# Output projection of a hybrid encoder layer: exact f32 products replaced by two rounded passes, folded last

## The chip, the cores and the metric

One Trainium2 chip, all 8 cores, each with 64 of the 512 tokens (its "own" tokens). The metric is the time in device microseconds of the slowest core for one execution of the program. On a core the trace tells of TensorE (PE, its weight loads PEld), VectorE (DVE), ScalarE (ACT), GpSimd (POOL) and SyncE's DMA queue (SPq).

## The reference, cut to what matters

```python
h = layer_norm(x, ln0_g, ln0_b)
proj = h @ w_in                                   # q, k, v and the Hyena columns
attn = windowed_gqa(q, k, v, rel_bias, sink)      # (512, 1024)
hyo = hyena(hy, ...)      # twice: z = gate * (fft convolution of z), (512, 1024)
mix = group_rms_norm(concat([attn, hyo]), mix_norm_g)    # groups of 128 columns
h = layer_norm(alpha * h + mix @ w_out, ln1_g, ln1_b)
ffn = peer(h, wq, subkeys, U, V)                  # 128 expert rows per token
h = layer_norm(alpha * h + ffn, ln2_g, ln2_b)
```

All in float32, d_model 2048. The change touches the Hyena half of `mix @ w_out` and the work around it.

## The kernel before, in words

Three stages follow each other. The first makes the filters' spectra, the second the input projection, the attention and, near its end, the attention half of the output projection. That half stays in `attn_halves` as two halves of 64 rows, to be added by a product with the constant `fold`. Already in the second stage a product with high and low parts is used: a weight is rounded (`float32r`, made by ScalarE's Copy), the rest of it is the difference weight minus rounded weight (made by VectorE or POOL), and the tokens' high and low parts lie side by side as 128 columns, so that two rounded passes and a fold give the product.

The third stage, `mixing_and_experts_stage`, is the one that the change touches. Its order of work is written out by hand, engine by engine, with semaphores.

The two long convolutions (`LongConvs`) are cut into 16 pieces m, 8 for each order. For each: PE transforms (`piece`), ScalarE keeps the even half (`keep_even`), VectorE folds and multiplies by the spectrum (`multiply`, in a ring of four places for the products), POOL adds the products up to the output spectrum (`combine`, three operations; the last piece's is VectorE's). `back` transforms the first order's four column blocks back, and VectorE gates them. For the second order only the own 64 tokens are transformed back, in two parts c of 512 columns (`Mixing.back`, "own"): ScalarE keeps the part, PE turns it, VectorE gates it (`gate`), ScalarE squares it, PE sums the squares by group (`sums`), ScalarE takes the root, and VectorE takes the reciprocal, multiplies and applies the gain (`normalise`), which lets `mix_ready` go up. Lists of steps set the order: `STEPS` for PE, `READS` for VectorE.

The Hyena half of the output projection is eight row blocks k of `w_out` (128 rows each, 1 MB), each with four quarters q of 512 columns, one accumulator bank for each quarter. Before, these were exact f32 products. `attention` began the sums with the fold of `attn_halves`, `product` added blocks 0 to 3 (part 0 of the own tokens), `last_products` blocks 4 to 7 quarter by quarter. `out_ready` counts the quarters that are done. `SecondNorm` takes their statistics, centres, turns, and `Routing` multiplies the tokens by `peer_wq` (16 blocks of 1 MB; the first four as two rounded passes, `first_chunk`, with `split_high` and `split_low`), scores the keys and picks the experts. Then POOL gathers expert rows, two rows of 8 KB per token at a time, 60 times and a few smaller ones, and VectorE multiplies and adds them.

SyncE issues all loads in one queue: the spectra for each piece, the blocks of `w_out` and `wq` between them, each as its place comes free. POOL's queue holds its combinations, then one low part of `wq` (`split_low` 0; the others are VectorE's, between the statistics), then the gathers.

## Time and profile before

| | |
|---|---|
| median of 3 runs | 1034.31 us (1030.65, 1034.31, 1059.5) |
| profiled execution, own time | 1028.55 us |
| its span on the slowest core (core 1) | 1025.9 us |
| spans of the cores | 1012.1 to 1025.9 us |
| busy PE, DVE, ACT, POOL | 623.3, 687.1, 275.5, 235.2 us |
| DMA, mean over the span | 232 GB/s |

Times in the trace are microseconds from the start of the span of core 1. A line L1603 is line 1603 of the kernel before; helpers give many operations one line, so that the tile's name tells them apart. An exact f32 product shows as two records for each instruction. A PE clock of 1.00 is 2.4 GHz, 0.50 is 1.2 GHz.

### The profile page before, as it was taken

The numbers are of one execution on the slowest core, as the hardware profiler recorded it, in microseconds if no ns is written. First come the engines' busy times: TensorE is split into PE (matmuls) and PEld (weight loads), VectorE is DVE, ScalarE is ACT, GpSimd is POOL, SyncE is SP. The second block draws the span as 40 slices with busy tenths as digits, with TensorE's granted clock in tenths as the row PEclk, the third lists the DMA queues.
The fourth block names the chain that finished last, engine by engine and source line by source line (L and its number), as shares of the span: only waits on it lengthen the run. The fifth ranks groups of instructions, "written<-read, shape, count | busy, mean of one in ns | idle before, by whom it ended". The sixth has DMA issues, their size and how long they took to land.

```text
span 1025.9 us, 9558 instructions; the slowest of 8 cores (1012.1 to 1025.9 us)
## 1 busy us (share of the span) xinstructions
PE 623.3 (61%) x2702; PEld 468.2 (46%) x2702; DVE 687.1 (67%) x960; ACT 275.5 (27%) x503; POOL 235.2 (23%) x181
## 2 busy tenths in 40 slices
PE   5898889999999999999999996800000000000004
PEld 3676679888778777878874562200000000000002
DVE  4888845454443556558566554897779878977876
ACT  1677615343333444320010332120002001100000
POOL 2466530000000000036443101232113211424320
PEclk9999989999999999988899998955555555555556
DMA  8636256634434435658233599999999999999995
GB/s 212 166 132 209 105 173 205 183 128 142 138 123 149 126 109 176 202 194 281 103 125 126 183 297 328 346 335 340 346 338 347 344 339 352 343 344 350 338 346 177
DMA packets 40967, 238.52 MB, mean 232 GB/s; under 512 B 5449, under 2 KB 10889, under 8 KB 28628
## 3 DMA queue, kind: packets, MB, share of 16 engines
q0 software_dynamic: 9968, 134.22, 38.0%
q1 hardware_dynamic: 30948, 103.70, 32.2%
q8 instruction: 22, 0.36, 0.1%
q14 instruction: 29, 0.24, 0.1%
HBM read 227.95 MB, written 9.96 MB: 232 GB/s over the span
## 4 chain that ended last, share of the span: by engine, by line
DMA 27%; PE 16%; DVE 7%; issue 5%; ACT 0%; DVEq 0%; POOLq 0%; ACTq 0%
DMA expert_pair_work<-peer_uv,picks 11%; DMA expert_pair_w_out<-peer_uv,picks 7%; DMA expert_pair_v<-peer_uv,picks 6%; PE mixing_acc L1251 6%; DVE expert_sums L1942 3%; PE mixing_acc L1262 3%; DMA expert_pair_x<-peer_uv,picks 3%; PE mixing_acc L1415 2%; PE mixing_acc L1625 1%; PE mixing_acc L1355 1%; PE mixing_acc L244 0%; PE mixing_acc L1616 0%; PE mixing_acc L1532 0%; PE mixing_acc L1617 0%; PE mixing_acc L1977 0%
## 5 line engine op out<-in xcount | busy, mean ns | idle before, releaser
L244 PE MATMUL mixing_acc<-ones_sb 128*128 128x128 f32 x60 | 8.7, 299 | 323.8 <-DVE expert_sums L1942 323.8
L244 PEld LDWEIGHTS mixing_acc<-ones_sb 128*128 128x128 f32 x60 | 8.1, 210 | 324.8 <-issue 324.7
L889 PE MATMUL in_acc<-h0T_split,in_w_split 128*128 128x512 f32 (+1 forms) x320 | 125.6, 393 | 7.5 <-DVE in_w_split L146 4.1
L890 PE MATMUL in_acc<-h0T_split,in_w_split 128*128 128x512 f32 (+1 forms) x320 | 125.4, 392 | 0.0
L891 PE MATMUL in_acc<-h0T_split,in_w_split 128*128 128x512 f32 (+1 forms) x320 | 125.3, 392 | 0.0
L146 DVE TENSOR_TENSOR in_w_split<-raw_weights,in_w_split 128x1024 fp32r<-128x1024 f32 x86 | 101.7, 1222 | 34.3 <-ACT in_w_split L140 34.2
L1309 POOL TENSOR_TENSOR products<-products,imaginary_part 128x512 f32<-128x512 f32 x15 | 19.1, 1271 | 350.7 <-DVE products L1290 350.7
L140 ACT ACTIVATE in_w_split<-raw_weights 128x1024 fp32r<-128x1024 f32 x88 | 89.1, 1053 | 27.3 <-DMA raw_weights<-w_in 24.8
L1892 DVE SCALAR_TENSOR_TENSOR expert_pair_work<-expert_pair_work,h 128x2048 f32<-128x2048 f32 x27 | 61.9, 2293 | 34.8 <-DMA expert_pair_work<-peer_uv,picks 34.8
L1916 ACT ACTIVATE expert_weights<-expert_dots 128x1 f32<-128x1 f32 x60 | 12.2, 203 | 271.7 <-DVE expert_pair_work L1892 125.1
L889 PEld LDWEIGHTS in_acc<-h0T_split,in_w_split 128*128 128x128 f32 x320 | 64.4, 201 | 20.3 <-issue 9.3
L891 PEld LDWEIGHTS in_acc<-h0T_split,in_w_split 128*128 128x128 f32 x320 | 64.5, 202 | 10.6
L890 PEld LDWEIGHTS in_acc<-h0T_split,in_w_split 128*128 128x128 f32 x320 | 64.4, 201 | 10.6
L1031 DVE TENSOR_TENSOR edges<-edge_taps,in_acc 128x7 f32<-128x7 f32 x16 | 2.6, 163 | 97.5 <-ACT conv L1122 97.5
L1251 PE MATMUL mixing_acc<-v_tok,dft 128*128 128x256 f32 x256 | 66.0, 424 | 1.1 <-PEq L768 1.1
L520 PE MATMUL filter_spectrum_acc<-taps_sum_difference,filter_dft 128*128 128x256 f32 x256 | 61.2, 386 | 8.7 <-DVE spectrum_piece L620 7.6
L1850 POOL DMA_INDIRECT expert_pair_work<-peer_uv,picks x27 | 37.4, 1385 | 120.1 <-DVE expert_sums L1942 112.6
L1942 DVE SCALAR_TENSOR_TENSOR expert_sums<-expert_pair_work,expert_weights,expert_sums 128x2048 f32<-128x2048 f32 x27 | 63.4, 2348 | 0.8 <-ACT expert_weights L1919 0.8
L1251 PEld LDWEIGHTS mixing_acc<-v_tok,dft 128*128 128x128 f32 x256 | 54.8, 215 | 11.4 <-issue 2.1
L520 PEld LDWEIGHTS filter_spectrum_acc<-taps_sum_difference,filter_dft 128*128 128x128 f32 x256 | 47.3, 191 | 18.1 <-issue 12.2
L1892 DVE SCALAR_TENSOR_TENSOR expert_pair_w_out<-expert_pair_w_out,h 128x2048 f32<-128x2048 f32 x16 | 36.6, 2290 | 16.3 <-DMA expert_pair_w_out<-peer_uv,picks 16.1
L1122 ACT ACTIVATE conv<-in_acc,tap_bias,taps 128x512 f32<-128x512 f32 x16 | 12.4, 778 | 110.9 <-PE in_acc L891 110.9
(326 smaller groups left out, 1337.9 us busy)
## 6 DMA issues: line engine op xcount, KB each, us to landing
raw_weights<-w_in SPq DMA_DIRECT2D x88, 512.0 KB, 5.3
spectra<-spectrum_piece SPq DMA_DIRECT2D x16, 512.0 KB, 3.1
filter_spectrum<-spectra SPq DMA_DIRECT2D x16, 512.0 KB, 4.7
h<-x SPq DMA_DIRECT2D x4, 1024.0 KB, 12.6
w_out_rows<-w_out SPq DMA_DIRECT2D x4, 1024.0 KB, 8.2
wq_in_Y<-peer_wq SPq DMA_DIRECT2D x4, 1024.0 KB, 10.8
wq_in_w_out<-peer_wq SPq DMA_DIRECT2D x4, 1024.0 KB, 10.7
w_pairs<-f_w SPq DMA_DIRECT2D x8, 256.0 KB, 7.1
```

Source lines behind the costliest of these rows:

```text
L140: act.activation(self.part(i, 0), self.raw[:, i % RAW, :], ACT.Copy).then_inc(self.hi_ready, 1)
L146: engine.tensor_tensor(self.part(i, 1), self.raw[:, i % RAW, :], self.part(i, 0).bitcast(F32), ALU.subtract).then_inc(self.lo_ready[i % 2], 1)
L520: mm = pe.matmul(piece_ps[:, i % 2, par, part * UNIT:(part + 1) * UNIT], dft[:, 2 * par + x, at:at + P], sums[:, u % 2, part, 2 * par + x, :],
L889: pe.matmul(out, hi, xs[:, 0, k, 0:cols], start=k == 0, stop=False)
L890: pe.matmul(out, hi, xs[:, 1, k, 0:cols], start=False, stop=False)
L891: mm = pe.matmul(out, lo, xs[:, 0, k, 0:cols], start=False, stop=k == KC - 1)
L1251: mm = pe.matmul(out[:, q, :], self.dft[:, 2 * par + x, part * 2 * P + j * P:part * 2 * P + (j + 1) * P], self.z_tok[:, 2 * par + x, self. ...
L1262: mm = pe.matmul(out[:, b, :], self.idft[:, f, b * P:(b + 1) * P], self.Y[:, c, f % 2, f // 2, b // 2, :], start=f == 0, stop=f == 3)
L1415: return pe.matmul(self.out(q), self.mix[:, k, :, :].rearrange("p h t -> p (h t)"), self.w[k][:, q * 512:(q + 1) * 512], start=False, stop ...
L1850: pool.indirect_dma_start(self.place(n).rearrange("p x c -> p (x c)"), None, a["peer_uv"], bass.IndirectOffsetOnAxis(self.routing.picks[:, ...
L1892: return dve.scalar_tensor_tensor(row, row, 1.0, self.h1[:, :], ALU.mult, ALU.mult, accum_out=self.dots[:, n:n + 1]).then_inc(self.dotted, 1)
L1942: dve.scalar_tensor_tensor(sums, self.place(n)[:, 1, :], self.weights[:, n:n + 1], sums, ALU.mult, ALU.add).then_inc(self.summed, 1)
```

## The change

- `Mixing`: each block k of `w_out` is rounded by ScalarE (`high`) and its rest is made by POOL (`low`), in place of the raw block; the normalised tokens are kept as a rounded and a rest half side by side (`mix`, now `float32r`). Each block and quarter is then two rounded passes.
- The attention half is no longer the start of the sums. When a quarter's rows are multiplied, VectorE adds the quarter of `attn_halves` to them (`sum_halves`), and a product with `fold` (`fold`) ends the quarter, and lets `out_ready` go up.
- The own back transform of part 0 stands behind piece 15, not behind piece 12; its turn, sums, gate and normalisation stand behind the last piece too. The own back transform of part 1 stands ahead of product 0, not behind product 1.
- The ring of VectorE's products has three places for four.
- The low parts of the first four blocks of `wq` are all POOL's.
- The loads: the order of `w_out` and `wq` in SyncE's queue changes with the places in which they lie, as the diff shows.

```diff
-    STEPS += [("piece", 12), ("own", 0), ("piece", 13), ("piece", 14), ("piece", 15)]
+    STEPS += [("piece", 12), ("piece", 13), ("piece", 14), ("piece", 15), ("own", 0)]
+    RING = 3
...
     def normalise(self, dve, link, c):
         self.norm.normalise(dve, link, self.groups(c), c)
-        dve.tensor_tensor(self.mix[:, 4 * c:4 * c + 4, :, :], self.groups(c).unsqueeze(2).to_broadcast(shape),
-                          self.gain[...].to_broadcast(shape), ALU.mult
+        link(dve.tensor_tensor(groups, groups, gain, ALU.mult))
+        link(dve.tensor_copy(self.mix[:, ks, 0, :], groups))
+        dve.tensor_tensor(self.mix[:, ks, 1, :], groups, self.mix[:, ks, 0, :].bitcast(F32), ALU.subtract
                           ).then_inc(self.mix_ready, 1)
...
+    def high(self, act, k):
+        act.wait_ge(self.landed[k], 16)
+        if k in (4, 5):
+            act.wait_ge(self.back_ready, 1)
+        if k in (6, 7):
+            act.wait_ge(self.convs.multiplied, 2 * LongConvs.NP)
+        act.activation(self.w_hi[k], self.w[k], ACT.Copy).then_inc(self.split_hi, 1)
+    def low(self, pool, k):
+        pool.wait_ge(self.split_hi, k + 1)
+        pool.tensor_tensor(self.w_lo[k], self.w[k], self.w_hi[k].bitcast(F32), ALU.subtract).then_inc(self.split_lo, 1)
+    def rows_product(self, pe, k, q):
+        both = self.mix[:, k, :, :].rearrange("p h t -> p (h t)")
+        pe.matmul(self.out(q), both, self.w_hi[k][:, q, :], start=k == 0, stop=False)
+        return pe.matmul(self.out(q), both, self.w_lo[k][:, q, :], start=False, stop=k == HC - 1)
...
+    def fold(self, pe, q):
+        pe.wait_ge(self.halves_summed, q + 1)
+        pe.matmul(self.out(q), self.consts["fold"][:, :], self.attn_halves[:, q, :], start=True, stop=True
+                  ).then_inc(self.out_ready, 1)
     def last_products(self, pe):
         pe.wait_ge(self.mix_ready, 2)
+        for k in range(HC // 2, HC - 2):
+            self.product(pe, k)
         for q in range(4):
-            for k in range(HC // 2, HC):
+            for k in (HC - 2, HC - 1):
                 if q == 0:
-                    pe.wait_ge(self.landed[k], 16)
+                    pe.wait_ge(self.split_lo, k + 1)
                 mm = self.rows_product(pe, k, q)
-            mm.then_inc(self.out_ready, 1)
+            mm.then_inc(self.rows_done, 1)
+            if q >= 1:
+                self.fold(pe, q - 1)
+        self.fold(pe, 3)
+    def sum_halves(self, dve, q):
+        dve.wait_ge(self.rows_done, q + 1)
+        dve.tensor_tensor(self.attn_halves[:, q, :], self.attn_halves[:, q, :], self.out(q), ALU.add
+                          ).then_inc(self.halves_summed, 1)
...
 # SyncE
-                if m < 10:
+                if m < 8:
                     load_w_out(m - 4)
-                if m == 11:
-                    load_wq(4)
             sp.wait_ge(convs.gated, 16)
             second.load_params(sp, a)
-            load_w_out(6)
+            load_w_out(4)
             sp.wait_ge(convs.u_ready, LongConvs.NP + 4)
-            load_wq(8)
+            load_w_out(5)
             sp.wait_ge(convs.u_ready, 2 * LongConvs.NP)
-            load_w_out(7)
-            load_wq(9)
-            sp.wait_ge(convs.multiplied, 2 * LongConvs.NP)
-            load_wq(11)
+            load_w_out(6, 7)
             sp.wait_ge(mixing.back_ready, 2)
-            load_wq(0, 1, 2, 3)
+            load_wq(0, 1)
+            sp.wait_ge(convs.y_ready, 2 * LongConvs.NP)
+            for k, tiles in enumerate(((2,), (3,), (4,), (5, 6))):
+                sp.wait_ge(mixing.product_done, k + 1)
+                load_wq(*tiles)
+            sp.wait_ge(mixing.out_ready, 4)
+            load_wq(7)
             routing.load(sp, a)
-            sp.wait_ge(mixing.out_ready, 4)
-            load_wq(5, 6, 7)
+            load_wq(8, 9, 11)
...
 # TensorE, behind the steps
-            mixing.attention(pe)
+            mixing.turn(pe, 0)
+            mixing.norm.sums(pe, mixing.sums(0), consts["ones"], 0)
+            mixing.back(pe, 1)
             mixing.product(pe, 0)
+            mixing.turn(pe, 1)
             mixing.product(pe, 1)
-            mixing.back(pe, 1)
-            mixing.product(pe, 2, (0,))
-            mixing.turn(pe, 1)
-            mixing.product(pe, 2, (1,))
             mixing.norm.sums(pe, mixing.sums(1), consts["ones"], 1)
-            mixing.product(pe, 2, (2, 3))
+            mixing.product(pe, 2)
...
 # ScalarE
                 convs.keep_even(act, m)
+                if m in (5, 7, 9, 11):
+                    mixing.high(act, (m - 5) // 2)
+            mixing.keep(act, 0)
+            mixing.high(act, 4)
+            mixing.norm.square(act, mixing.groups(0), 0)
+            mixing.norm.root(act, mixing.sums(0), 0)
+            mixing.high(act, 5)
+            mixing.high(act, 6)
             mixing.keep(act, 1)
             mixing.norm.square(act, mixing.groups(1), 1)
             mixing.norm.root(act, mixing.sums(1), 1)
+            mixing.high(act, 7)
...
 # VectorE, behind the last piece
+            mixing.gate(dve, 0)
             dve.wait_ge(convs.y_ready, 2 * LongConvs.NP - 1)
             convs.combine(dve, 2 * LongConvs.NP - 1)
+            mixing.normalise(dve, link, 0)
             mixing.gate(dve, 1)
             mixing.normalise(dve, link, 1)
...
 # POOL
                 convs.combine(pool, m)
-            routing.split_low(pool, 0)
+                if m in (5, 7, 9, 11):
+                    mixing.low(pool, (m - 5) // 2)
+            for k in range(4, HC):
+                mixing.low(pool, k)
+            for j in range(4):
+                routing.split_low(pool, j)
```

## Rows read from the trace of the kernel before

**Rows 1.** Busy time by stage: stretch; busy us (instructions) by engine; PE clock, DMA share, GB/s.

```profile
680.00:1000.00 320.00, 0.00 (x0) 0.00 (x0) 260.25 (x250) 31.49 (x111) 88.01 (x58) 0.50 1.00 345
```

**Rows 2.** The chain of waits, 500 to 640 us: start, us, what.

```profile
554.27 0.69 DVE products L1309
...
556.57 5.34 PE mixing_acc L1355 x16
...
563.46 0.44 DVE mixT L1383
...
565.26 21.31 PE mixing_acc L1415 x44
```

**Rows 3.** Timeline of VectorE: start, us, operation, count, [idle before, releaser].

```profile
535.88 0.42 DVE L1383 TENSOR_TENSOR mixT<-mixing_acc,x 128x256 f32<-128x256 f32 x1 [3.69 <-PE mixing_acc L1376]
...
540.90 1.75 DVE L195 RECIPROCAL hyena_norm_rms<-hyena_norm_rms 128x256 f32<-128x256 f32 x1
...
544.96 0.68 DVE L1276 TENSOR_TENSOR mixing_acc<-input_even,mixing_acc 128x512 f32<-128x512 f32 x1
...
549.61 0.69 DVE L1276 TENSOR_TENSOR mixing_acc<-input_even,mixing_acc 128x512 f32<-128x512 f32 x1
...
565.99 1.75 DVE L195 RECIPROCAL hyena_norm_rms<-hyena_norm_rms 128x256 f32<-128x256 f32 x1 [2.11 <-ACT hyena_norm_rms L190]
...
568.38 0.69 DVE L1391 TENSOR_TENSOR mix_twice<-mixT,group_gain 128x512 f32<-128x512 f32 x1
```

**Rows 4.** Timeline of PE: a piece, eight exact output products, two rounded `wq` passes.

```profile
531.66 3.72 PE L1251 MATMUL mixing_acc<-v_tok,dft 128*128 128x256 f32 x16
...
547.28 7.37 PE L1415 MATMUL mixing_acc<-w_out_rows,mix_twice 128*128 128x512 f32 x16
...
598.12 0.39 PE L1616 MATMUL mixing_acc<-wq_hi,h_turned_parts 128*128 128x512 f32 x1
598.35 0.39 PE L1617 MATMUL mixing_acc<-wq_lo,h_turned_parts 128*128 128x512 f32 x1
```

**Rows 5.** Timelines of POOL and VectorE in the same stretch, 541 to 580 us.

```profile
541.81 1.27 POOL L1316 TENSOR_TENSOR output_spectrum<-products 128x512 f32<-128x512 f32 x1 [0.20 <-POOL products L1309]
...
570.53 4.53 POOL L1603 TENSOR_TENSOR wq_lo<-wq_in_Y,wq_hi 128x2048 fp32r<-128x2048 f32 x1 [17.45 <-ACT wq_hi L1598]
...
543.46 1.57 DVE L1391 TENSOR_TENSOR mix_twice<-mixT,group_gain 128x512 f32<-128x512 f32 x1
...
573.77 3.44 DVE L1603 TENSOR_TENSOR wq_lo<-wq_in_Y,wq_hi 128x2048 fp32r<-128x2048 f32 x1 [4.70 <-ACT wq_hi L1598]
...
577.74 2.27 DVE L1603 TENSOR_TENSOR wq_lo<-wq_in_Y,wq_hi 128x2048 fp32r<-128x2048 f32 x1
```

**Rows 6.** Timelines of POOL and VectorE in the first stage, 76 to 84 us.

```profile
78.87 1.27 POOL L644 TENSOR_TENSOR w_lo<-w_sum_difference,w_hi 128x512 fp32r<-128x512 f32 x1 [1.04 <-ACT w_hi L678]
80.09 1.73 POOL L630 TENSOR_TENSOR h0T_split<-norm_y,h0T_split 128x512 fp32r<-128x512 f32 x1
...
78.97 1.71 DVE L597 TENSOR_TENSOR abs_taps<-abs_taps,taps_sum_difference 128x512 f32<-128x512 f32 x1
80.79 1.59 DVE L598 SCALAR_TENSOR_TENSOR abs_taps<-taps_sum_difference,abs_taps 128x512 f32<-128x512 f32 x1
```

**Rows 7.** Timeline of ScalarE: second root, and the first rounding of a `wq` block.

```profile
565.41 0.47 ACT L190 ACTIVATE hyena_norm_rms<-mixing_acc,hyena_norm_eps 128x256 f32<-128x256 f32 x1 [0.97 <-PE mixing_acc L182]
568.48 1.91 ACT L1598 ACTIVATE wq_hi<-wq_in_Y 128x2048 fp32r<-128x2048 f32 x1 [2.59 <-DMA wq_in_Y<-peer_wq]
```

**Rows 8.** Timeline of SyncE's queue: issue of the first four `wq` blocks.

```profile
561.98 3.03 SPq L2121 DMA_DIRECT2D wq_in_Y<-peer_wq  x4
```

**Rows 9.** Timeline of PE, four small products behind a long and a short idle time.

```profile
630.17 0.66 PE L1644 MATMUL mixing_acc<-ident_sb,query_rows 64*128 64x64 f32 x4 [7.88 <-ACT query_rows L1666]
...
648.24 0.43 PE L1644 MATMUL mixing_acc<-ident_sb,query_rows 64*128 64x64 f32 x4 [0.89 <-ACT query_rows L1666]
```

**Rows 10.** Busy time by stage, the four us behind that idle time.

```profile
630.00:634.00 4.00, 3.15 (x14) 1.87 (x15) 2.13 (x1) 0.80 (x3) 0.00 (x0) 0.50 0.96 319
```

More of the change, by code:

```diff
@@ L1348, in back @@
         if c == 1:
[L1350 removed]
+            pe.wait_ge(self.convs.re_ready, 2 * LongConvs.NP)
         pe.wait_ge(self.convs.y_ready, LongConvs.NP + 4 * c + 4)
@@ L1462, in load_params, with statistics, vector_first @@
         sp.dma_start(self.cols[:, :, :], a["ln1_cols"]).then_inc(self.cols_landed, 16)
-    def vector_first(self, dve, link, between):
+    def statistics(self, dve, q):
+        dve.wait_ge(self.mixing.out_ready, q + 1)
+        return self.norm.quarter(dve, q, self.mixing.out(q))
+    def vector_first(self, dve, link):
         for q in range(4):
-            between(q)
-            dve.wait_ge(self.mixing.out_ready, q + 1)
-            last = self.norm.quarter(dve, q, self.mixing.out(q))
-        link(last)
+            self.mixing.sum_halves(dve, q)
+            if q >= 1:
+                self.statistics(dve, q - 1)
+        link(self.statistics(dve, 3))
         self.norm.variance(dve)
@@ L2116, in load_w_out @@
                 for k in ks:
-                    sp.dma_start(w_out[k], a["w_out"][k]).then_inc(mixing.landed[k], 16)
+                    sp.dma_start(w_out[k], quarters(a["w_out"][k])).then_inc(mixing.landed[k], 16)
             def load_wq(*ns):
```

104 lines of the change are left out of this document (52 added, 52 removed).

## The prediction

> **What bounds the kernel now.** I read the busy times by stage first, then the chain of waits between 500 and 640 us, then the timeline of each engine there. From 680 to 1000 us the DMA share is 1.00 at 345 GB/s with PE idle [rows 1]: the gathers of expert rows bound the last 400 us, and whatever moves the first picks moves the end by the same amount. The picks are reached by one chain [rows 2]. PE's pieces hold it until 535 us, then VectorE (gate, products of pieces 13 to 15, and in between the first normalisation), then VectorE's own last combination (554.27 to 556.5), the own back transform (556.57, 5.34 us), turn, gate, sums and second normalisation, and then 21.31 us of output products in a row. The last of the four quarters is ready there, at 586.6. I measure the change by when `out_ready` 4 comes; behind it nothing of the computation changes.
>
> **What the change takes off.** (a) VectorE no longer stands 3.69 us for the turned own part after piece 12, nor runs gate, reciprocal, two products and the next piece's start between pieces 13 and 15: piece 15 began at 549.61, and starting from 532.2 at the spacing of undisturbed pieces (4.65 us, 544.96 to 549.61) it now begins at 541.5 [rows 3]. Piece 15 ends its products at 546.2, the gate takes 0.4, and the last combination (2.15 us) would end at 548.8 instead of 556.4: 7.6 us. PE keeps up: three pieces of 3.7 us [rows 4] behind 526.2 (where own part 0 began before; the next piece, at 531.66, followed it) and the own part behind them end at 542.3 to 543.5. (b) An exact f32 product of 512 columns costs 0.92 us (16 records, that is 8 instructions, in 7.37 us) and 0.97 over the last stretch of 22; a rounded pass comes every 0.23 us [rows 2, 4]. A row block of a quarter is two passes, 0.46. Behind the second `mix_ready` stood 17.5 us (569.07 to 586.6 [rows 2, 3]): the rest of block 3 and 16 products. Now: blocks 4 and 5, 16 passes, 3.7; blocks 6 and 7, 16 passes, 3.7, with two folds (exact, 0.93 each) among them, 1.9; then the last sum of halves on VectorE 0.8 and the last fold 1.0. That makes 11.1: 6.4 us off. Blocks 0 to 3 hide behind the normalisations.
>
> **What it adds in plain work.** Product 0 (8 passes, 1.85) now stands between own back and turn where 1.05 stood, and product 1 ahead of the sums: by PE's order own back's end to the sums' end goes from 3.4 to 4.9, +1.5. The second normalisation has two more links (gain, rounded copy and difference for one product): 3.08 becomes 3.9, +0.8. The ring of three products costs nothing: piece m now waits for combination m-3, done 7 us or more before in every case (a combination ends some 4 us behind its piece's products, pieces are at least 4.65 apart); POOL's low parts of blocks 0 to 3 (4.53 each [rows 5]) fall behind combinations 5, 7, 9 and 11, delay combinations 6 and 7 by 4, and nobody waits for these in that time; ScalarE's 1.91 fits in its idle 3 to 12 us. SP issues the eight `w_out` blocks as before, but blocks 4, 8, 9 and 11 of `wq`, 4 MB, are moved from before 554 us to behind the products and `out_ready`. Of these 5 blocks (7 to 11) instead of 4 lie between `out_ready` 4 and the last four loads; a block is 3.1 to 3.3 us, and the window of 15 us holds nearly five. The first gather queues behind them: 0 to 3.1 us later, I take 1.
>
> **What it adds in waits: the ports of VectorE and POOL.** POOL now runs eight differences of 128x2048 in a row where it ran one, right beside the critical work of VectorE. The trace shows what an operation of VectorE with two SBUF inputs does then. The 128x512 one takes 0.69 alone [rows 2], 1.71 and 1.59 beside POOL, and POOL's takes 1.73 instead of 1.27: they go in turns, one whole instruction each [rows 6]. At 543.46 it is the same (1.57 for 0.69). POOL's 4.53 us stretched VectorE's 2.27 us difference to 3.44: it made way only when POOL had ended [rows 5]. VectorE's operations with one input in PSUM (the fold of pieces 14 and 15, 0.68 and 0.69) and the reciprocal within SBUF (1.75 beside POOL's 541.81 and alone) are not held [rows 3, 5]. So every two-input operation of VectorE waits for the running 4.53 us difference, as long as POOL has the next one ready.
> First place, the last combination (three such operations). ScalarE keeps own part 0 at 543.4, its high part 4 ends by 545.3 to 546.1, POOL starts low part 4 there, just before VectorE comes at 546.6. VectorE's first operation ends at about 551; high part 5 is ready 4.4 us after the gate's start (gate to root's end 2.4, from 563.46 to 565.88, then 1.91 [rows 2, 7]), 550.6, so low part 5 goes between the first and second operation and low part 6 between second and third. The spectrum is ready at 561.0 instead of 548.8, +12.2 (if low part 5 comes 0.2 late, two turns only, +7.4). Own back starts 4.5 us later than before.
> Second place, the second normalisation. High part 7 ends and the reciprocal ends at the same moment (1.91 against 1.75 and two gaps behind the root [rows 3, 7]); the slowest of eight cores counts, so I let POOL come first. Low part 7 ahead of the product, the `wq` difference 0 ahead of the gain, 1 ahead of the last subtraction: 16.85 us from the root instead of 3.85, +13.0. With VectorE first it is +8.5. The copy has one input; by the nearest row (the reciprocal) it is not held. The `wq` blocks have landed by then: issued at own back's end, first landing 6.5 us later (561.98 to 568.48 [rows 7, 8]), the root ends 5.5 behind it.
> The Trainium skill, "SBUF — State Buffer", section "Who interferes with whom", says that a one-input fp32 copy within SBUF can also take both ports and so contends. By that the copy waits one more turn and the sum is 4.8 us longer, by the reciprocal's row it is not; no copy of this kind runs beside POOL in this trace.
> Third, PE's clock. After 7.88 us of idleness four small products took 0.66 instead of 0.43 [rows 9], and the granted clock was 0.50, that is 1.2 GHz, over 4 us of work [rows 10]. PE will stand 13 us before own back and 13 again before block 4: 2 us each, +4 (bounds 0 and 4).
>
> **Sum.** -7.6 +12.2 +1.5 +0.8 +13.0 -6.4 +4 +1 = +18.5; against the profiled execution's own 1028.55 that is 1047. The fastest run shown lies 2.1 above it, the median 5.8; I forecast 1049. A measurement of this kernel can tell 2% (20.7 us, so 1013.6 and 1055) from no change.
>
> **Rivals.** (1) VectorE is not held on the critical operations, say because POOL's parts start later or the engines share: then only (a), (b), +1.5 and +0.8 count, -11.7, no cold clock; the 16 MB of `wq` between 554 and the picks just fill the DMA engines and give 1 or 2 back: 1028.55-10+2 = 1021. It decides at 546.6: VectorE's three combination operations 0.7 us each in a row. For it: only short waits are seen before. Against: five cases above, none otherwise. Chance 0.13. (2) The lock bites in one place, or each time a turn less (7.4 instead of 12.2, 8.5 instead of 13.0, one cold start): 1030 to 1040, chance 0.2. (3) Slower beyond 2%: the rounded copy is held too, or a further turn falls in the second normalisation. The place is the four operations behind the second root; the price is one more POOL instruction and VectorE's own, 4.8, which with a carried-over DMA block of 2 more gives 1049+6.8 = 1056. It decides when POOL has `wq` difference 2 ready (18 us behind own back's end) before VectorE's last subtraction. For it: the copy, unlike every operation seen unheld but the reciprocal, has input and output in SBUF and runs at more than the reciprocal's pace; against it: that reciprocal [rows 3, 5]. Chance 0.17. The rule of the Trainium skill's page "SBUF — State Buffer" named above is this rival's. (4) Passes rounded but as dear as exact ones: against it the rows of `wq`, 0.23 [rows 4]; below 0.03, in the tails.
>
> **Numbers.** My forecast, both places held, 1040 to 1055: 0.5. Range: it leaves out rival 1 and the end of rival 3: 1028 to 1058. Slower by over 2%: rival 3 and the upper end of the main case, 0.23. Faster by over 2% would need 9 us more than rival 1 gives: 0.02. Within 2%: 0.75.
>
> **What would show it.** VectorE's combination behind piece 15: operations of up to 4.5 us each, spectrum near 561, not 549. Own back start near 561. Second normalisation: product, gain and subtraction 3 to 5 us each in the timeline. POOL without gaps. Passes 0.23 apart, output products behind `mix_ready` in 11 to 13 us. PE clock 0.50 at own back's start. Last: first gather about 18 us later, the stretch behind as long as before. If own back starts by 550, the first place is wrong; if the gathers' stretch shortens, the DMA term is.

## The result, and the profile after

| | before | after |
|---|---|---|
| median of 10 runs | 1031.5 us (1029.88 to 1066.02) | 1049.18 us (1045.42 to 1076.15) |
| ratio, 95% interval | | 1.0164 [1.0141, 1.0186] |
| profiled execution, own time | 1028.55 us | 1043.66 us |
| its span, slowest core (core 1 in both) | 1025.9 us | 1042.1 us |
| busy DVE, POOL | 687.1, 235.2 us | 710.6, 281.7 us |

The kernel after is slower by 1.6%, which by the 2% bound is no change and by the interval of its ratio is a real loss of 17 us. Every ratio here compares only executions in which no die ran at a lower clock than the other.

In the fences of this section lines are those of the kernel after (L1389 is the gate, L196 the product of the normalisation); in an experiment's fence they are those of its own kernel. First the timeline of VectorE on core 1: start, us, line, operation, count, and in brackets the idle time before and what ended it.

```profile
544.93 0.42 DVE L1389 TENSOR_TENSOR mixT<-mixing_acc,x 128x256 f32<-128x256 f32 x1
545.26 0.68 DVE L1311 TENSOR_TENSOR products<-products,imaginary_part 128x512 f32<-128x512 f32 x1
546.12 4.74 DVE L1318 TENSOR_TENSOR output_spectrum<-products 128x512 f32<-128x512 f32 x1 [0.17 <-DVE products L1311]
550.79 4.98 DVE L1319 TENSOR_TENSOR output_spectrum<-products 128x512 f32<-128x512 f32 x1
...
561.05 0.29 DVE L1399 CAST mix_split<-mixT 128x256 fp32r<-128x256 f32 x1
...
568.74 1.75 DVE L195 RECIPROCAL hyena_norm_rms<-hyena_norm_rms 128x256 f32<-128x256 f32 x1 [2.69 <-ACT hyena_norm_rms L190]
570.60 4.80 DVE L196 TENSOR_TENSOR mixT<-mixT,hyena_norm_rms 128x256 f32<-128x256 f32 x1
575.51 4.54 DVE L1398 TENSOR_TENSOR mixT<-mixT,group_gain 128x256 f32<-128x256 f32 x1
580.16 4.41 DVE L1399 CAST mix_split<-mixT 128x256 fp32r<-128x256 f32 x1
584.67 4.53 DVE L1400 TENSOR_TENSOR mix_split<-mixT,mix_split 128x256 fp32r<-128x256 f32 x1
...
603.21 0.70 DVE L219 BATCH_NORM_STATS2 norm_stats<-mixing_acc 128x6 f32<-128x512 f32 x1 [0.48 <-PE mixing_acc L1439]
```

The gate stands at 544.9, so the last combination comes 9 us earlier than before [rows 2]. VectorE gives nearly all of it back: two of its three operations take 4.7 and 5.0 us, and the spectrum is ready at 555.8 where it was at 556.4. Behind the second reciprocal four operations last 18.3 us together, among them the rounded copy (CAST) with 4.41 us, which took 0.29 at 561.05 with POOL idle. The product of the first normalisation is held too (557.53, 2.88 us for 0.43, beside POOL's difference that ends at 560.13), but it costs nothing: its tokens are ready at 561.86, and PE is in the own back transform until 563.10. Now POOL's timeline in the same stretch.

```profile
545.50 4.81 POOL L1415 TENSOR_TENSOR w_out_lo_x<-w_out_rows_x,w_out_hi_Y 128x2048 fp32r<-128x2048 f32 x1 [1.77 <-ACT w_out_hi_Y L1410]
550.28 4.94 POOL L1415 TENSOR_TENSOR w_out_lo_v<-w_out_rows_v,w_out_hi_Y 128x2048 fp32r<-128x2048 f32 x1
555.18 4.95 POOL L1415 TENSOR_TENSOR w_out_lo_v<-w_out_rows_v,w_out_hi_G 128x2048 fp32r<-128x2048 f32 x1
570.59 4.53 POOL L1415 TENSOR_TENSOR w_out_lo_dft<-w_out_rows_dft,w_out_hi_G 128x2048 fp32r<-128x2048 f32 x1 [10.46 <-ACT w_out_hi_G L1410]
575.09 9.33 POOL L1642 TENSOR_TENSOR wq_lo_Y<-wq_in_Y,wq_hi 128x2048 fp32r<-128x2048 f32 x2
584.37 9.23 POOL L1642 TENSOR_TENSOR wq_lo_work<-wq_in_work,wq_hi 128x2048 fp32r<-128x2048 f32 x2
...
630.27 1.11 POOL L1889 DMA_INDIRECT expert_pair_x<-peer_uv,picks  x1 [36.66 <-DVE picks L1787]
```

Each long operation of VectorE ends 0.3 to 0.6 us behind a difference of POOL: 550.86 behind 550.31, 555.77 behind 555.22, 575.40 behind 575.12. Only L1311 escaped, since it began 0.24 us ahead of POOL's first difference. In the second normalisation POOL's low part 7 begins at 570.59 and VectorE's product at 570.60: POOL came first, as forecast. But POOL does not work without gaps, as the prediction's list of signs has it: it stands 10.46 us ahead of that low part. PE's timeline shows the two cold starts.

```profile
537.50 5.37 PE L1361 MATMUL mixing_acc<-output_spectrum,idft 128*32 128x512 f32 x16
...
555.91 7.19 PE L1361 MATMUL mixing_acc<-output_spectrum,idft 128*32 128x512 f32 x16 [8.75 <-DVE output_spectrum L1319]
...
589.45 0.76 PE L1420 MATMUL mixing_acc<-w_out_hi_Y,mix_split 128*128 128x512 f32 x1 [17.77 <-DVE mix_split L1400]
590.01 0.63 PE L1421 MATMUL mixing_acc<-w_out_lo_x,mix_split 128*128 128x512 f32 x1
590.44 0.63 PE L1420 MATMUL mixing_acc<-w_out_hi_Y,mix_split 128*128 128x512 f32 x1
...
593.85 0.39 PE L1420 MATMUL mixing_acc<-w_out_hi_Y,mix_split 128*128 128x512 f32 x1
```

And the stretches of that time: us; busy us (instructions) of PE, PEld, DVE, ACT, POOL; granted clock, DMA share, GB/s.

```profile
556.00:560.00 4.00, 4.00 (x8) 0.85 (x10) 3.90 (x2) 0.00 (x0) 4.00 (x1) 0.54 0.00 0
...
590.00:594.00 4.00, 4.00 (x11) 3.12 (x10) 0.00 (x0) 0.00 (x0) 3.60 (x1) 0.52 0.02 4
594.00:598.00 4.00, 3.96 (x18) 2.78 (x16) 1.36 (x2) 0.00 (x0) 0.00 (x0) 1.00 0.00 0
```

The same own back transform takes 5.37 us at full clock and 7.19 us behind 8.75 us of idleness. Behind 17.77 us of idleness ten passes come 0.43 us apart before they come 0.23 apart. The last quarter's statistics start at 603.21, where they stood near 586.7 before. From there everything is 16 us later, up to the first gather (630.27, before 614.06) and the end of the span (+16.2).

The place of the gate in the span differs by 20 us and more between cores and executions of the same kernel, as the pieces ahead of it start and run at different times. In what follows each core is therefore measured from its own gate of part 0 to the start of its last quarter's statistics. In the profiled run after that is 57.0 to 59.9 us, and how many of the three combination operations are held differs by core: one on cores 0, 2 and 6, two on the others. All four of the second normalisation are held on every core. Before, the gate stood elsewhere, so piece 12 (its first operation on VectorE) is the common mark: from there to the last statistics it was 59.3 to 61.3 us on the eight cores before, and from there to the new gate it is 18.7 to 19.1 after. The difference, 40.6 us on core 1 and up to 42.7 on the others, some 42, is what the new order has to beat.

### The profile page after: what moved, and what is told of

Its sections match the earlier page's. It is cut to its first block, busy times and chain, and to the rows that moved or that the text cites. A ratio compares the mean times of both kernels' runs of the same rounds, so it can differ in the third digit from the quotient of the medians.

```text
span 1042.1 us, 9615 instructions; the slowest of 8 cores (1030.5 to 1042.1 us)
## 1 busy us (share of the span) xinstructions
PE 614.3 (59%) x2702; PEld 469.4 (45%) x2702; DVE 710.6 (68%) x965; ACT 290.1 (28%) x511; POOL 281.7 (27%) x192
## 4 chain that ended last, share of the span: by engine, by line
DMA 29%; PE 15%; DVE 8%; issue 4%; ACT 0%; DVEq 0%; POOLq 0%; ACTq 0%
DMA expert_pair_work<-peer_uv,picks 14%; DMA expert_pair_w_out<-peer_uv,picks 7%; DMA expert_pair_x<-peer_uv,picks 6%; PE mixing_acc L1253 5%; PE mixing_acc L1264 3%; DMA expert_pair_v<-peer_uv,picks 3%; DVE expert_sums L1981 3%; PE mixing_acc L1664 1%; PE mixing_acc L1420 1%; PE mixing_acc L1361 1%; PE mixing_acc L1421 1%; DVE output_spectrum L1319 0%; DVE mixT L196 0%; DVE mixT L1398 0%; DVE mix_split L1400 0%
## 5 line engine op out<-in xcount | busy, mean ns | idle before, releaser
L889 PE MATMUL in_acc<-h0T_split,in_w_split 128*128 128x512 f32 (+1 forms) x320 | 123.6, 386 | 7.4 <-DVE in_w_split L146 4.4
L891 PE MATMUL in_acc<-h0T_split,in_w_split 128*128 128x512 f32 (+1 forms) x320 | 123.3, 385 | 0.0
L890 PE MATMUL in_acc<-h0T_split,in_w_split 128*128 128x512 f32 (+1 forms) x320 | 123.2, 385 | 0.0
L1311 POOL TENSOR_TENSOR products<-products,imaginary_part 128x512 f32<-128x512 f32 x15 | 19.1, 1272 | 322.0 <-DVE products L1292 322.0
L140 ACT ACTIVATE in_w_split<-raw_weights 128x1024 fp32r<-128x1024 f32 x88 | 89.0, 1054 | 27.4 <-DMA raw_weights<-w_in 25.1
L1955 ACT ACTIVATE expert_weights<-expert_dots 128x1 f32<-128x1 f32 x60 | 12.2, 204 | 270.8 <-DVE expert_pair_work L1931 123.6
L889 PEld LDWEIGHTS in_acc<-h0T_split,in_w_split 128*128 128x128 f32 x320 | 63.0, 197 | 20.4 <-issue 9.6
L891 PEld LDWEIGHTS in_acc<-h0T_split,in_w_split 128*128 128x128 f32 x320 | 63.1, 197 | 10.4
L890 PEld LDWEIGHTS in_acc<-h0T_split,in_w_split 128*128 128x128 f32 x320 | 63.0, 197 | 10.4
L520 PEld LDWEIGHTS filter_spectrum_acc<-taps_sum_difference,filter_dft 128*128 128x128 f32 x256 | 48.3, 195 | 17.4 <-issue 11.2
```

Source lines behind the costliest of these rows:

```text
L140: act.activation(self.part(i, 0), self.raw[:, i % RAW, :], ACT.Copy).then_inc(self.hi_ready, 1)
L520: mm = pe.matmul(piece_ps[:, i % 2, par, part * UNIT:(part + 1) * UNIT], dft[:, 2 * par + x, at:at + P], sums[:, u % 2, part, 2 * par + x, :],
L889: pe.matmul(out, hi, xs[:, 0, k, 0:cols], start=k == 0, stop=False)
L890: pe.matmul(out, hi, xs[:, 1, k, 0:cols], start=False, stop=False)
L891: mm = pe.matmul(out, lo, xs[:, 0, k, 0:cols], start=False, stop=k == KC - 1)
L1311: engine.tensor_tensor(im, im, self.im_part[:, m % self.RING, :, :], ALU.add).then_inc(self.im_ready, 1)
```

## The experiments

The theory: an operation of VectorE with two inputs in SBUF (and, as it now seems, the copy within SBUF) takes turns with POOL, one whole instruction each, so that each 128x2048 difference of POOL (4.5 to 5 us) that is ready holds one short operation of the critical chain. The rivals: the wait is a semaphore's or an engine's own and not POOL's; the loss is PE's clock; or the new order of PE's work costs it. Three chips were used, and each time is set beside runs of the kernel before on the same chip. The unaltered kernel after was run again on the second chip alone (after_again, with scalar_copy, reorder_only and vector_and_clock); where the others are compared with it, that goes by ratios or traces of different chips.

**after_again.** The kernel after, beside three of the experiments, for their chip.

> The changed kernel unaltered, as the measure for the other kernels on the same chip. Theory: the last combination has one or two of its three operations held (4.5 to 5 us each), the four behind the second root all four; ratio 1.016 again. Rival (the turns differ so much between executions that the result was one draw): a ratio outside 1.012 to 1.021.

Before 1030.12 us (11 runs), this 1042.65, ratio 1.0118 [1.0049, 1.0187]; gate to last quarter 57.5 to 61.2 us. One or two combination operations are held, depending on the core, and the second place has 4.8, 4.5, 4.4 and 4.5 us on all eight. The ratio's centre lies just under the 1.012 that was named as the bound for a mere draw, and its interval holds 1.016 as well, so that it decides nothing. So in these two executions the second place is a fixed price, and the first one depends on which engine comes first.

**halves.** POOL's differences cut in two, nothing else (`split_low` is changed in the same way).

```diff
-        pool.tensor_tensor(self.w_lo[k], self.w[k], self.w_hi[k].bitcast(F32), ALU.subtract).then_inc(self.split_lo, 1)
+        for part in (slice(0, 2), slice(2, 4)):
+            last = pool.tensor_tensor(self.w_lo[k][:, part, :], self.w[k][:, part, :],
+                                      self.w_hi[k][:, part, :].bitcast(F32), ALU.subtract)
+        last.then_inc(self.split_lo, 1)
```

> The changed kernel with each of POOL's differences of 128x2048 cut into two of 128x1024, the same work in twice as many instructions. Theory (VectorE and POOL take turns at a shared port, one whole instruction each): a held operation of VectorE waits 2.4 us instead of 4.5; the last combination ends near 551.5 instead of 555.8, the four held operations of the second normalisation take 11 to 12 us instead of 18.6, the fourth quarter is ready near 592 instead of 603, the time falls by 9 to 12 us. Rival (the two engines share a bandwidth in proportion, or VectorE waits for data): the same bytes in the same time, no change beyond 1 us.

Before 1011.45 us (20 runs), this 1016.62 (7 runs), ratio 1.0065 [1.0039, 1.0091]. VectorE's timeline on the slowest core, and in the second fence one row of POOL's:

```profile
527.72 1.97 DVE L1311 TENSOR_TENSOR products<-products,imaginary_part 128x512 f32<-128x512 f32 x1
529.86 2.58 DVE L1318 TENSOR_TENSOR output_spectrum<-products 128x512 f32<-128x512 f32 x1 [0.17 <-DVE products L1311]
532.37 2.83 DVE L1319 TENSOR_TENSOR output_spectrum<-products 128x512 f32<-128x512 f32 x1
...
550.85 2.64 DVE L196 TENSOR_TENSOR mixT<-mixT,hyena_norm_rms 128x256 f32<-128x256 f32 x1
...
556.08 2.26 DVE L1399 CAST mix_split<-mixT 128x256 fp32r<-128x256 f32 x1
```

```profile
526.78 5.11 POOL L1416 TENSOR_TENSOR w_out_lo_x<-w_out_rows_x,w_out_hi_Y 128x1024 fp32r<-128x1024 f32 x2
```

Every held operation has lost half its length, with the same work on both engines and the same order of semaphores. All three combination operations are held here, on all cores, and still gate to last quarter is 47.5 to 48.0 us, 10 less than after. That the length of POOL's instruction sets the wait is shown by this, and no rival foretells it.

**second_free.** POOL waits for the second normalisation ahead of low part 7 and the `wq` differences.

```diff
-            for k in range(4, HC):
+            for k in range(4, HC - 1):
                 mixing.low(pool, k)
+            pool.wait_ge(mixing.mix_ready, 2)
+            mixing.low(pool, HC - 1)
```

> The changed kernel, but POOL waits for the second part of the tokens (mix_ready 2) before its difference of block 7 and those of wq. Theory: the four operations behind the second root take 1.9 us together instead of 18.6, PE stands 1 us instead of 17.8, low part 7 (4.5 us) comes just behind blocks 4 and 5, the fourth quarter is ready near 584.5 instead of 603 (18.6 less). Of it 2 to 4 us are lost later, as the last wq difference then runs into VectorE's low parts of the turned tokens; the time falls by 14 to 18 us. Rival (the wait moves to split_lo, PE stands for POOL instead): less than 5 us gained.

This 1019.07 us (8 runs), ratio 1.0051 [1.0021, 1.0082]. The four operations take 0.4, 0.4, 0.3 and 0.4 us on all cores, the copy with them, and gate to last quarter falls to 39.3 to 40.0 us. But by the ratios the time gains some 12 us and not the 14 to 18 expected, as the differences now end later. VectorE and, below, PE on the slowest core:

```profile
579.39 3.78 DVE L1529 TENSOR_TENSOR h_turned_parts<-h_turned,h_turned_parts 128x256 fp32r<-128x256 f32 x1
```

```profile
583.31 0.77 PE L1655 MATMUL mixing_acc<-wq_hi,h_turned_parts 128*128 128x512 f32 x1 [3.98 <-DVE h_turned_parts L1529]
583.87 0.63 PE L1656 MATMUL mixing_acc<-wq_lo_Y,h_turned_parts 128*128 128x512 f32 x1
```

The first low part of the turned tokens meets POOL's last `wq` difference, is held 3.4 us, and PE starts the query products at 1.2 GHz behind the wait. From last statistics to first gather it is 32.9 us against 27.1: 5.8 us are lost there, more than the 2 to 4 expected. Here a difference that was only put off fell on a later operation of VectorE with two inputs in SBUF.

**first_free.** The opposite: POOL waits for the first normalisation ahead of low part 4.

```diff
+            pool.wait_ge(mixing.mix_ready, 1)
             for k in range(4, HC):
                 mixing.low(pool, k)
```

> The kernel after, with POOL waiting for mix_ready 1 ahead of low part 4, so that none of its long differences lies beside the last combination. Turns theory, from the rows of after (spectrum 555.8 where the gate came at 545): the three operations of the combination take 0.7 us each, the spectrum is ready 2.5 us behind the gate, near 547.4, own back 1 runs from there (5.4 us, as PE has not stood), and mix_ready 1 comes near 551. POOL then begins its eight differences, 36 us of them, so that the second normalisation still meets them: four held operations, some 20 us from the second reciprocal to mix_ready 2. That gives mix_ready 2 near 579 against 589 and the last quarter near 593 against 603: 8 to 10 us less than after. Rival, that the first place only moves time: the second normalisation then waits for more turns, and the last quarter stays at 600 or later. Second rival: the first place was not held by POOL at all, and the three operations still take up to 5 us each.

Of its four executions two can be compared, 1012.95 and 1016.98 us, against 1005.96 to 1008.0 before; that is too little for a ratio. The trace is clear. The combination takes 0.68, 0.69, 0.68 us on all cores, and the second normalisation is held again, its first operation for less long (2.0 to 4.1 us by core, the other three as in after; VectorE, slowest core):

```profile
530.37 0.69 DVE L1318 TENSOR_TENSOR output_spectrum<-products 128x512 f32<-128x512 f32 x1 [0.17 <-DVE products L1311]
...
546.99 3.04 DVE L196 TENSOR_TENSOR mixT<-mixT,hyena_norm_rms 128x256 f32<-128x256 f32 x1
550.14 4.55 DVE L1398 TENSOR_TENSOR mixT<-mixT,group_gain 128x256 f32<-128x256 f32 x1
```

Gate to last quarter is 48.1 to 48.7 us, 10 below after. Both rivals fall: the first place was held by POOL, and freeing it doesn't only move the time. One detail was foretold wrong: own back still takes 6.6 to 8.2 us, not 5.4, since PE stands 3.67 us between turn and sums and 0.36 behind them, and starts cold.

**low_on_vector.** VectorE makes the differences of blocks 4 to 7 itself, in the times in which it waits for PE and ScalarE, and `wq` difference 3 behind the turned tokens; POOL starts `wq` 0 to 2 when block 7 is done; ScalarE rounds block 7 ahead of part 1.

```diff
             mixing.normalise(dve, link, 0)
+            mixing.low(dve, 4)
+            mixing.low(dve, 5)
             mixing.gate(dve, 1)
+            mixing.low(dve, 6)
             mixing.normalise(dve, link, 1)
+            mixing.low(dve, 7)
...
-            for k in range(4, HC):
-                mixing.low(pool, k)
-            for j in range(4):
+            pool.wait_ge(mixing.split_lo, HC)
+            for j in range(3):
                 routing.split_low(pool, j)
```

> The changed kernel, but the differences of w_out blocks 4 to 7 are VectorE's (2.3 us each, in its gaps behind the first normalisation, behind the gate and behind the second normalisation), high part 7 is made before own part 1 is kept, POOL makes wq differences 0 to 2 only behind them, VectorE the last one behind the turned tokens. Theory: no operation of VectorE is held, the output spectrum is ready at 547.4, own back starts at 547.5 with PE's clock up, the fourth quarter is ready near 574 (29 less than 603, 12.7 less than before the change); the gathers follow by 10 us or more earlier than before: 1020 to 1024 us, ratio 0.987 to 0.992. Rival (VectorE is full: four more differences of 2.3 us lie on its path as POOL's do now): a time between before and the changed kernel, ratio above 1.0.

This 1003.65 us (10 runs), ratio 0.9907 [0.9888, 0.9926]: 9 us faster than before and some 26 faster than after by the two ratios. The ratio is the one expected. VectorE, then PE on the slowest core, then the stretch with its granted clock:

```profile
537.38 2.29 DVE L1415 TENSOR_TENSOR w_out_lo_v<-w_out_rows_v,w_out_hi_Y 128x2048 fp32r<-128x2048 f32 x1
...
549.07 2.28 DVE L1415 TENSOR_TENSOR w_out_lo_dft<-w_out_rows_dft,w_out_hi_G 128x2048 fp32r<-128x2048 f32 x1
```

```profile
530.05 0.74 PE L182 MATMUL mixing_acc<-hyena_norm_squares,ones_sb 128*128 128x256 f32 x2 [3.66 <-ACT hyena_norm_squares L178]
531.60 8.16 PE L1361 MATMUL mixing_acc<-output_spectrum,idft 128*32 128x512 f32 x16 [0.82 <-DVE output_spectrum L1319]
```

```profile
532.00:536.00 4.00, 4.00 (x8) 0.87 (x8) 3.58 (x6) 4.00 (x3) 0.00 (x0) 0.50 0.00 0
```

The difference takes VectorE 2.29 us, half of POOL's 4.53, and lies in gaps in which it stood before; nothing is held in either place. Gate to last quarter is 30.4 to 32.1 us. So what the change takes off is real: without the waits it wins 9 us, where rival (1) gave it 7.5. Against the expectation the clock was not up at own back, which takes 6.4 to 8.2 us; this is what is left.

**scalar_copy.** ScalarE makes the rounded copy of the normalised tokens, in place of VectorE.

```diff
-        link(dve.tensor_copy(self.mix[:, ks, 0, :], groups))
...
+        dve.wait_ge(self.mix_hi, c + 1)
...
+    def copy(self, act, c):
+        act.wait_ge(self.gained, c + 1)
+        act.activation(self.mix[:, 4 * c:4 * c + 4, 0, :], self.groups(c), ACT.Copy).then_inc(self.mix_hi, 1)
```

> The changed kernel, but the rounded copy of the normalised tokens is ScalarE's (behind the rounding of wq block 1, so that POOL still has its differences ready), and no longer VectorE's. Theory (the one-input copy takes POOL's port as well and costs a turn of its own): three held operations instead of four behind the second root, the second normalisation 4 to 4.6 us shorter, ratio 0.004 lower than the changed kernel's. Rival (the copy only stood in a wait that the subtraction behind it would have had anyway): below 1 us.

Of its four executions (1033.63 to 1038.87 us) one can be compared, 1037.14 beside after_again's 1040.48 to 1042.65; that is too little for a ratio, and the trace has to decide. The last of VectorE's three operations, and below it ScalarE's copy:

```profile
576.97 4.05 DVE L1402 TENSOR_TENSOR mix_split<-mixT,mix_split 128x256 fp32r<-128x256 f32 x1 [0.61 <-ACT mix_split L1407]
```

```profile
576.45 0.42 ACT L1407 ACTIVATE mix_split<-mixT 128x256 fp32r<-128x256 f32 x1 [6.09 <-DVE mixT L1400]
```

ScalarE's copy takes 0.42 us with POOL busy beside it. From the end of the root to `mix_ready` 2 it is 16.1 us where it was 20.6, on all cores: one turn less, so the copy had cost a turn of its own. On the cores on which two combination operations are held, gate to last quarter is 53.5 to 54.3 us where after_again has 57.5 to 58.1. On core 6 of this run all three combination operations are held (4.0, 5.0, 5.0), and the spectrum comes 14.4 us behind the gate: the three turns of the prediction's main case do occur.

**reorder_only.** The kernel before with the own back transforms moved, and with them turn, sums, gate and normalisation of part 0, one bank and the waits that this needs: exact products, no new differences.

```diff
-    STEPS += [("piece", 12), ("own", 0), ("piece", 13), ("piece", 14), ("piece", 15)]
+    STEPS += [("piece", 12), ("piece", 13), ("piece", 14), ("piece", 15), ("own", 0)]
...
+            mixing.turn(pe, 0)
+            mixing.norm.sums(pe, mixing.sums(0), consts["ones"], 0)
+            mixing.back(pe, 1)
             mixing.attention(pe)
```

> The kernel before, with one part of the change alone: own back transform, turn, sums, gate and normalisation of part 0 behind piece 15, own back 1 ahead of the products; the output products stay exact f32, in the order fold, blocks 0 to 7. Theory: the output spectrum is ready 8 to 9 us earlier, and nothing of it reaches the end, as PE has 36 exact products of 0.93 to 1.05 us behind it and now stands idle for 3 to 4 us ahead of own back: the fourth quarter 2 to 4 us later, ratio 1.002 to 1.004. Rival (the terms of the sum add up): the 7.6 us appear at the end, ratio 0.993.

Of its four executions two can be compared, 1032.11 and 1017.28 us against 1025.92 to 1031.36 before. They lie too far apart to tell anything, so the time leaves the rival (the 7.6 us appear at the end) open, and the argument rests on the trace of the first of them. PE and, below, VectorE on the slowest core:

```profile
549.07 4.49 PE L1402 MATMUL mixing_acc<-attn_out_halves,fold_sb 128*128 128x512 f32 x8
553.39 9.63 PE L1415 MATMUL mixing_acc<-w_out_rows,mix_twice 128*128 128x512 f32 x18
```

```profile
568.05 4.81 DVE L196 TENSOR_TENSOR mixT<-mixT,hyena_norm_rms 128x256 f32<-128x256 f32 x1
```

The spectrum is ready 2.5 us behind the gate on all cores, so the order by itself holds nothing there. But the exact products of the first blocks, which lay beside the pieces and the combination before, now stand between own back and the turn (14 us on PE), and the one `wq` difference of POOL meets the second normalisation. Gate to last quarter is 46.3 to 53.1 us, 4 to 11 more than before the change where 2 to 4 were expected; 4.4 of it is the held product, which was not. So in this trace the order without the rounded passes doesn't bring its 8 us. The passes without the order were not run.

**clock_kept.** The kernel after with 32 and 66 small products on PE where it stands ahead of own back 1 and of block 4.

```diff
             mixing.norm.sums(pe, mixing.sums(0), consts["ones"], 0)
+            keep_clock(pe, acc[:, 1, :], consts["ones"], 32)
             mixing.back(pe, 1)
...
             mixing.product(pe, 3)
+            keep_clock(pe, acc[:, 7, :], consts["ones"], 66)
             mixing.last_products(pe)
```

> The changed kernel with 32 and 66 small products on ones (0.23 us each) put into PE's two idle stretches, before own back 1 and before block 4, as the kernel does elsewhere. Theory (the cold clock costs 2 us each): own back takes 5.4 instead of 7.2 us, the first ten passes of block 4 and 5 come 0.23 apart instead of 0.43, the fourth quarter is ready 3.5 to 4 us earlier, the time falls by 3 to 4 us. Rival (the cold stretches are covered by VectorE's and POOL's waits): no change.

This 1031.09 us (5 runs), ratio 1.0205 [1.0140, 1.0270], which neither shows nor excludes the 3 to 4 us. In the trace own back is 5.3 to 5.4 us on six cores, and on cores 3 and 4, with two operations held and both stretches at full clock, gate to last quarter is 54.6 us where after's cores with two held have 58.0 to 59.9: the 3.5 to 4 us, in the stretch. PE's rows are those of core 1, where three combination operations were held:

```profile
528.20 8.94 PE L244 MATMUL mixing_acc<-ones_sb 128*128 128x128 f32 x64
541.06 7.01 PE L1361 MATMUL mixing_acc<-output_spectrum,idft 128*32 128x512 f32 x16 [3.93 <-DVE output_spectrum L1319]
...
574.52 0.47 PE L1420 MATMUL mixing_acc<-w_out_hi_Y,mix_split 128*128 128x512 f32 x1 [3.12 <-DVE mix_split L1400]
574.83 0.39 PE L1421 MATMUL mixing_acc<-w_out_lo_x,mix_split 128*128 128x512 f32 x1
```

On this core PE still stood 3.93 us ahead of own back, which took 7.01. Ahead of block 4 it stood 3.12 us behind the small products, and the passes come 0.23 us apart from the first on: `mix_ready` 2 to the last statistics is 11.9 us instead of 14.0. But on cores 0, 2, 5 and 6, with the same 3.1 us left over, the first pass takes 0.77 and that stretch 13.3 to 14.8. So with the turns as they are, the products didn't cover PE's idleness everywhere. The size of the term is confirmed, its worth in time is not: the experiment is inconclusive there.

**vector_and_clock.** low_on_vector with 14 small products behind turn 0 and 3 behind the sums.

> The kernel with VectorE's differences (low_on_vector), and besides 14 and 3 small products on ones in PE's idle time between the turn and the sums of part 0 and behind the sums (3.7 and 0.8 us). Theory: the granted clock stays at 1.00 through own back 1, which takes 5.4 us instead of 6.4 to 8.2; 1 to 2.8 us earlier picks; ratio 0.988 to 0.990 instead of 0.9907. Rival (own back is slow there for another reason, or PE's small products delay the sums): no gain.

This 1017.21 us (7 runs), ratio 0.9896 [0.9838, 0.9954]. PE on core 2, and below the stretch with its clock:

```profile
529.02 5.34 PE L1361 MATMUL mixing_acc<-output_spectrum,idft 128*32 128x512 f32 x16 [0.22 <-DVE output_spectrum L1319]
```

```profile
532.00:536.00 4.00, 4.00 (x15) 1.86 (x12) 3.90 (x4) 2.75 (x3) 0.00 (x0) 1.00 0.00 0
```

Own back is 5.3 us on cores 0 to 5, and gate to last quarter 29.3 on all six, 1 to 2.8 below low_on_vector. On cores 6 and 7, whose mean granted clock was 0.79 against 0.81 to 0.82, the small products took longer and held up the sums: own back began 2.6 us behind the spectrum, took 6.5 us, and the stretch is 35.2. In the time the two kernels can't be told apart, their ratios overlap. That work in PE's idle time does away with the cold start is shown; that this is worth having is not.

The kernels side by side. The third column is the second less the 42 us of before, the last one the ratio's centre less 1, times the median of before on that chip.

| kernel | gate to last quarter, us | less 42 | measured, us |
|---|---|---|---|
| after (profiled), core 1 | 58.3 | +16 | +17 |
| halves | 47.5 to 48.0 | +6 | +6.6 |
| second_free | 39.3 to 40.0, and 5.8 behind | +3.5 | +5.2 |
| first_free | 48.1 to 48.7 | +6 | +5 to +11 (single runs) |
| low_on_vector | 30.4 to 32.1 | -11 | -9.4 |
| after_again | 57.5 to 61.2 | +16 to +19 | +12 (interval +5 to +19) |
| scalar_copy | 53.5 to 58.0 | +12 to +16 | +7 (single run) |
| reorder_only | 46.3 to 53.1 | +4 to +11 | +2, -13 (single runs) |
| clock_kept | 54.6 to 59.6 | +13 to +18 | +21 (interval +14 to +27) |
| vector_and_clock | 29.3, on two cores 35.2 | -13, -7 | -11 (interval -17 to -5) |

In the first five rows the stretch accounts for the time to within 2 us, or within the spread of single runs. In the last five the time is known too poorly to test it, and the single runs of scalar_copy and reorder_only do not follow it; why is open.

## Why the prediction came out, and which of its steps did not

The time was forecast as 1049 us and came as 1049.18. That it agrees so closely is luck: the sum behind it, +18.5 us, stands against +16.2 in the span, 2 us were added because other executions lay above the profiled one, and the two largest errors (-3.8 and +3.6) cancelled. Core 1, before to after:

| step | forecast, us | measured, us |
|---|---|---|
| (a) VectorE's pieces earlier, from piece 12 on | -7.6 | -7.9 |
| piece 12 itself earlier in this execution | 0 | -1.1 |
| lock, last combination | +12.2 | +8.4 |
| own back with a cold clock | +2 | +1.9 |
| PE's order, own back to the root | +1.5 | +1.6 |
| two more links, and lock in the second normalisation | +13.8 | +17.4 |
| (b) rounded passes, first ones cold | -4.4 | -3.6 |
| DMA, last statistics to the first gather | +1 | -0.3 |
| sum, before rounding | +18.5 | +16.2 |

- **The mechanism was right**: the change's gains were there, and POOL's long differences took them back and more. low_on_vector has the same passes and the same order of PE and no hold, and it is 9 us faster than before where after is 17 slower; halves and first_free move the time between the two as the holds shrink. low_on_vector also rounds block 7 earlier and leaves `wq` difference 3 to VectorE; what these two bring was not run apart.
- **First place, +12.2: the term was mis-sized.** The prediction let POOL's first difference come "just before VectorE". POOL came at 545.50, as reckoned, but VectorE at 545.26, 1.3 us earlier than reckoned: the pieces followed each other every 4.66 us, as forecast, but core 1 had begun piece 12 at 526.3 and not at 527.4, a term that the sum doesn't have. One operation slipped through, and the lock cost 8.4. Over cores and runs the place costs 4.3 (one held), 7.5 to 8.6 (two) or 11.8 to 11.9 (three), by which of the two engines comes first and when the next rounded block is ready. A meeting of two engines within 0.3 us is no single number; the ends (7.4 and 12.2) stood in the text and one more, 4.3, was missing.
- **Second place, +13.0: the step that failed is "by the nearest row (the reciprocal) it is not held".** The copy is held: 4.41 us beside POOL, 0.29 without [after, 580.16 and 561.05], 0.42 on ScalarE in scalar_copy with 4.5 us gained. Of the 17.4 measured, the copy is 4.1. This was rival (3)'s step, and it came true; that the time stayed below that rival's 1056 is owed to the operation that escaped in the first place. What the Trainium skill's page "SBUF — State Buffer", section "Who interferes with whom", says of a copy, that it can take the shared ports and contend, is what this trace shows with 4.41 us against 0.29; the reciprocal, 1.74 us beside POOL at 555.69 and 1.75 with POOL idle at 568.74, was the wrong neighbour. (Of the two folds that the prediction read as not held, only the one at 549.61 stood beside a running operation of POOL; at 544.96 POOL's last one had ended, at 544.49.)
- **(b) was 0.8 short.** 0.24 of it is the time from the last subtraction's end to the first pass (589.21 to 589.45), which the sum left out; the rest lies in the folds and the last sum of halves, and was not taken apart. A pass at full clock comes every 0.23 us, as reckoned.
- **The clock, +4 for two cold starts**: 1.9 in own back, and ten passes by 0.20, which is 2.0. The 1.9 is core 1's: own back had been cold before on cores 0, 2 and 3 (6.8 to 7.0 us, 5.34 on the others), and after it takes 7.0 to 8.3 on all eight.
- **DMA, +1: there was none.** The first gather stands 27.1 us behind the last statistics in after and 27.4 before. From its issue to the first use of its rows it is 10.7 us after and 11.2 before. So the blocks moved behind `out_ready` cost nothing; the DMA share was 0.26 from 580 to 600 us and 0.83 from 600 to 630. The gathers' stretch is untouched: 344 GB/s at a share of 1.00 from 700 to 1000 us, as in [rows 1].
- **The rivals.** (1), no lock, fell: the combination is far from 0.7 us an operation; its price is what low_on_vector measured. (2), one turn less, holds for the first place alone, and the second place made up for it. (4) fell with the first warm pass.
- **One thing the prediction's manner hid**: it added (a) and (b) as if each stood by itself. reorder_only's trace shows the order alone without its gain, since PE's exact products then come into the path, so that (a) taken by itself would have been wrong there. What (b) gives by itself was not run.

## What to carry to other kernels

When work is handed to POOL because it "has time", look at the operations of VectorE that stand beside it: each one with two inputs in SBUF, and the copy within SBUF, waited here for the running instruction of POOL, so the price is nearly POOL's instruction length times the number of such short operations in the critical chain, as long as POOL has the next instruction ready. Three cures were measured here against the kernel after: VectorE does the work itself in its own gaps (half the time for each, 26 us off), POOL's instructions are cut in halves (10 us off), or POOL is made to wait until the chain has passed (12 us off; 5.8 of its gain went to a hold at the next place). These figures compare ratios of two chips; beside after_again's 1.0118 [1.0049, 1.0187] only the first is clear of noise in the time, and for the other two it is the traces that show the holds shrink. And price each operation of a chain by a row of the same kind, a copy by a copy.

## What the runs showed of the hardware that was not expected

- A float32 to float32r copy of 128x256 within SBUF on VectorE, with one input, waits for POOL like an operation with two inputs (4.41 us, alone 0.29), while the reciprocal of the same shape doesn't (1.74 beside POOL, 1.75 alone). With POOL's instruction halved the copy's wait halves too (2.26).
- POOL, with its instructions back to back, doesn't get ahead of VectorE twice: in the second normalisation exactly one VectorE operation goes between two differences, on all cores of both profiled executions of it.
- POOL pays little: its difference takes 4.53 us in the second normalisation and 4.81 to 4.95 beside the combination.
- TensorE was granted 0.50 (1.2 GHz) behind 3.66 us of idleness, two short products and 0.82 us more (low_on_vector), so that the own back transform starts cold even when nothing is held. Behind the same 3.1 us in clock_kept it was cold on cores 0, 2, 5 and 6 (first pass 0.77 us) and at full clock on the others (0.47 on core 1); what made the difference stays open.
